# Two-layer attention encoder in float32: 632 TensorE transposes replaced by VectorE 32x32 transposes and a trip through HBM

## The edit

VectorE transposes in blocks of 32x32. For a group of q, k or the next layer's input (eight 128x128 squares) and for a head (four squares of probabilities, two of the gate), one VectorE transpose turns all 32x32 blocks into a staging tile. SyncE then writes four stores, each of 32 partitions, into a scratch tensor in HBM, and ScalarE's queue issues one load that brings the blocks to their places. ScalarE and VectorE split from the landed tile in SBUF. Three PSUM tiles are gone (their space is unused), the landing and staging tiles overlay others, the bias has one buffer instead of two, and the steps of a head are stretched.

```diff
-Q_ROUNDS = {"A": (5, 6), "C": (3, 4)}
-BQ_ROUNDS, BK_ROUNDS = (1, 2), (3, 4)
-HEAD_STEP = {"A": 7, "B": 5, "C": 5}
+QB = 32
+NQ = P // QB
+HEAD_X = 3 * TT
+TURN_X = TT * HB
+TURN_AT = {"k_norm": (3,), "A": (3,), "k": (0,), "C": (0,), "qk": (0, 3), "h": (0, 3)}
+SP_LEAD = 7
+FETCH_AFTER, SPLIT_AFTER = 2, 4
+HEAD_STEP = {"A": 8, "B": 5, "C": 5}
-TO_PROBS, TO_PT, TO_GT, TO_PV, TO_Y, TO_REST = 1, 3, 4, 5, 6, 7
+TO_PROBS, TO_TURN, TO_FETCH, TO_PT, TO_PV, TO_Y, TO_REST = 1, 2, 4, 5, 7, 7, 8
...
+    head_turn = nc.dram_tensor("head_turn", [NQ, QB, NQ, HEAD_X * QB], F32, kind="Internal").ap()
+    group_turn = nc.dram_tensor("group_turn", [2, NQ, QB, NQ, TURN_X * QB], F32, kind="Internal").ap()
...
+            def put_head(p, i):                      # SyncE
+                sp.wait_ge(head_turned, p.batch * HB + i + 1)
+                for q in range(NQ):
+                    rows = slice(q * QB, (q + 1) * QB)
+                    sp.dma_start(head_turn[:, :, q].rearrange("j a n -> a j n"),
+                                 head_stage[rows].rearrange("p j x r -> p j (x r)")).then_inc(head_out, 16)
...
+                i = head_at(p, b, TO_FETCH)          # ScalarE
+                    act.wait_ge(head_out, 16 * NQ * (h + 1))
+                        act.wait_ge(y_split, h)
+                    nc.scalar.dma_start(flat(head_land), head_turn.rearrange("j a q n -> (j a) (q n)")) \
+                        .then_inc(head_in, 16)
                 i = head_at(p, b, TO_PT)
-                    act.wait_ge(pt_filled, h + 1)
-                    nc.scalar.activation(probsT_hi[:], tr_ps[:], ACT.Copy).then_inc(pt_hi_ready, 1)
+                    act.wait_ge(head_in, 16 * (h + 1))
+                    nc.scalar.activation(headT_hi[:, :, :2 * TT], head_land[:, :, :2 * TT], ACT.Copy) \
+                        .then_inc(pt_hi_ready, 1)
...
+                    columns = head_stage[:].rearrange("p j x r -> p x j r")     # VectorE, at TO_TURN
+                    nc.vector.transpose(columns[:, :2 * TT], probs[:].rearrange("p t (k j r) -> p (t k) j r", k=TT, j=NQ))
...
+                    nc.vector.transpose(columns[:, 2 * TT:], zb[:, :, i * HD:(i + 1) * HD].rearrange("p t (j r) -> p t j r", j=NQ)) \
+                        .then_inc(head_turned, 1)
...
+            def turn(p, k):                          # VectorE, a group; put_turn stores it, ScalarE loads it
+                nc.vector.transpose(stage[:].rearrange("p j x r -> p x j r"),
+                                    source[:].rearrange("p t (h j r) -> p (t h) j r", h=HB, j=NQ)).then_inc(turned, 1)
...
                 i = head_at(p, b, TO_PT)             # TensorE
-                    for kt in range(TT):
-                        for t in range(TT):
-                            last = nc.tensor.transpose(tr_ps[:, kt, t * P:(t + 1) * P],
-                                                       probs[:, t, kt * P:(kt + 1) * P], ident[:])
                 i = head_at(p, b, TO_GT)
-                    for t in range(TT):
-                        last = nc.tensor.transpose(o_ps[:, 1, t * P:(t + 1) * P], zb[:, t, i * HD:(i + 1) * HD], ident[:])
                 i = head_at(p, b, TO_PV)
                     for kt in range(TT):
-                        last = three_passes(o_ps[:, 0], hi[:, kt, cols], lo[:, kt, cols], probsT_hi[:, kt],
-                                            probsT_lo[:, kt], kt == 0, kt == TT - 1)
+                        keys = [by_tokens(tile[:, :, kt:2 * TT:TT]) for tile in (headT_hi, headT_lo)]
+                        last = three_passes(o_ps[:].rearrange("p (t q r) -> p t q r", t=TT, q=NQ), hi[:, kt, cols],
+                                            lo[:, kt, cols], keys[0], keys[1], kt == 0, kt == TT - 1)
...
-                    for k, dst, m in rounds_at(p, b):
-                        heads_round(p, k, zb if p.side == "qk" and dst == "k" else za, m)
```

More of the change, by code:

```diff
@@ L118, in __init__ @@
         self.batch0, self.x_batch0, self.v0 = batch, x_batch, v
-        self.x_uses = {"none": 0, "k_norm": 2, "k": 2, "A": 2, "B": 0, "C": 2, "qk": 4, "h": 4}[side]
+        self.x_uses = {"none": 0, "k_norm": 1, "k": 1, "A": 1, "B": 0, "C": 1, "qk": 2, "h": 2}[side]
     def at(self, i):
@@ L197, in kv_head, with turns_at @@
     return {"A": p.batch, "B": None, "C": p.batch - (8 if p.batch0 < 12 else 12)}[p.side]
[L200 to L208, removed]
+def turns_at(p, b):
+    return [k for k, step in enumerate(TURN_AT.get(p.side, ())) if step == b]
 def ahead(p, b):
@@ L229, in build @@
 def build(nc, x, x_cols, w_in_ab, w_out_ab, w_in_c, w_out_c, norm_cols, q_norm, k_norm, final_w, bias_b, sinks,
-          ident_c, cos_c, sin_c, neg_dist_c, slopes_c, out):
+          cos_c, sin_c, neg_dist_c, slopes_c, out):
     weights = {"in_ab": w_in_ab, "out_ab": w_out_ab, "in_c": w_in_c, "out_c": w_out_c}
@@ L260, in build @@
         zb, _ = place("zb", [P, TT, GRP], F32)
[L261 to L264, removed]
+        qT_hi, q_at = place("qT_hi", [P, TURN_X, P], F32R)
+        qT_lo, _ = place("qT_lo", [P, TURN_X, P], F32R)
+        kT_hi, k_at = place("kT_hi", [P, TURN_X, P], F32R)
+        kT_lo, k_lo_at = place("kT_lo", [P, TURN_X, P], F32R)
         v_hi, _ = place("v_hi", [P, TT, GRP], F32R)
@@ L269, in build @@
         probs, p_at = place("probs", [P, TT, SEQ], F32)
-        probsT_hi, _ = place("probsT_hi", [P, TT, SEQ], F32R)
-        probsT_lo, _ = place("probsT_lo", [P, TT, SEQ], F32R)
-        y, _ = place("y", [P, SEQ], F32)
         table, t_at = place("table", [P, 4, TT, HD], F32)
-        ident, _ = place("ident", [P, P], F32)
+        top[0] -= TT * HD * 4
+        headT_hi, headT_at = place("headT_hi", [P, NQ, HEAD_X, QB], F32R)
+        headT_lo, land_at = place("headT_lo", [P, NQ, HEAD_X, QB], F32R)
         norm_w, _ = place("norm_w", [P, 2, KC], F32)
@@ L300, in build @@
         swap, _ = place("swap", [P, TT, GRP], F32, at=q_at)
+        head_stage, _ = place("head_stage", [P, NQ, HEAD_X, QB], F32, at=headT_at)
+        head_land, _ = place("head_land", [P, NQ, HEAD_X, QB], F32, at=land_at)
+        landing, _ = place("landing", [P, NQ, TURN_X, QB], F32, at=headT_at)
+        q_stage, _ = place("q_stage", [P, NQ, TURN_X, QB], F32, at=q_at)
+        k_stage, _ = place("k_stage", [P, NQ, TURN_X, QB], F32, at=k_at)
+        h_stage, _ = place("h_stage", [P, NQ, TURN_X, QB], F32, at=k_lo_at)
         norm_bc, _ = place("norm_bc", [P, 2, HD], F32, at=p_at)
-        bias, _ = place("bias", [P, 2, TT, SEQ], F32, at=t_at)
+        bias, _ = place("bias", [P, TT, SEQ], F32, at=t_at)
         dist, _ = place("dist", [P, TT, SEQ], F32, at=t_at)
@@ L308, in build, with k_of @@
         sc_ps = ctx.enter_context(nc.psum_tensor("sc_ps", [P, TT, SEQ], F32))
-        tr_ps = ctx.enter_context(nc.psum_tensor("tr_ps", [P, TT, SEQ], F32))
-        o_ps = ctx.enter_context(nc.psum_tensor("o_ps", [P, TT, SEQ], F32))
-        x_ps = ctx.enter_context(nc.psum_tensor("x_ps", [P, 2, SEQ], F32))
+        o_ps = ctx.enter_context(nc.psum_tensor("o_ps", [P, SEQ], F32))
+        flat = lambda tile: tile[:].rearrange("p a x r -> p (a x r)")
+        by_tokens = lambda ap: ap.rearrange("p q t r -> p t q r")
+        gateT = by_tokens(head_land[:, :, 2 * TT:])
+        q_of = lambda tile, i, t: tile[:, t * HB + i]
+        def k_of(tile, kv):
+            heads = tile[:].rearrange("p (t h) n -> p t h n", t=TT)
+            return heads[:, :, kv] if isinstance(kv, int) else \
+                heads[:, :, bass.ds(kv, 1)].rearrange("p t a n -> p t (a n)")
         def sem(name):
@@ L323, in build @@
         raw_loaded = [sem(f"raw_loaded{k}") for k in range(RING)]
[L324 removed]
+        bias_loaded = sem("bias_loaded")
         dist_loaded = sem("dist_loaded")
@@ L350, in build @@
         roped = sem("roped")
-        x_filled = sem("x_filled")
+        turned = sem("turned")
+        turn_out = sem("turn_out")
+        turn_in = sem("turn_in")
         x_hi = sem("x_hi")
-        x_drained = sem("x_drained")
+        x_split = sem("x_split")
         scored = sem("scored")
@@ L378, in build, with turn_tiles @@
         TABLE_STEPS, ROPE_STEPS = 8, 9
+        def turn_tiles(p, k):
+            if p.side == "h":
+                return (za, zb)[k], (k_stage, h_stage)[k], None, None
+            if p.side in ("k_norm", "k") or k == 1:
+                return (za, zb)[k], k_stage, kT_hi, kT_lo
+            return za, q_stage, qT_hi, qT_lo
         block = ctx.enter_context(nc.Block())
@@ L408, in load_bias, with put_turn @@
                 head = (p.batch - 4) * HB + i
[L409 to L414, removed]
+                sp.wait_ge(maxima, maxima_after("B", p.batch * HB + i - 1))
                 src = bias_b[bass.ds(head, 1)].rearrange("a (t p) k -> p (a t) k", p=P)
-                sp.dma_start(bias[:, i % 2], src).then_inc(bias_loaded[i % 2], 16)
+                sp.dma_start(bias[:], src).then_inc(bias_loaded, 16)
+            def put_turn(p, k):
+                sp.wait_ge(turned, p.x0 + k + 1)
```

(178 more changed lines are left out.)

31 lines of the change are left out of this document (10 added, 21 removed).

## The computation

```python
h = rms_norm(x, wn[0]); z = h @ w_in_ab            # 4096 x 11264
qa, ka, va, qb, kb, vb, gate = split_cols(z, ...)  # A: 16 heads of 128, 4 kv heads; B: 16 heads
qa, ka = axial_rope(rms_norm(qa)), axial_rope(rms_norm(ka))
oa = softmax(qa @ ka.T * scale) @ va               # per head, 256 x 256
ob = softmax(qb @ kb.T * scale + bias) @ vb        # 2-D window given by the bias
x = x + (concat(oa, ob) * silu(gate)) @ w_out_ab
h = rms_norm(x, wn[1]); q, k, v, gate = split_cols(h @ w_in_c, ...)   # C: 32 heads, 8 kv heads
oc = softmax_with_sink(q @ k.T * scale - slope * dist) @ v            # window of 128
x = x + (oc * silu(gate)) @ w_out_c
return rms_norm(x, final_norm_w)
```

## Where the time went without the edit

| | |
|---|---|
| time, median of 3 runs | 2900.94 us (2899.44 to 2901.31) |
| the profiled execution: its time, its span | 2900.93 us, 2899.2 us |
| granted TensorE clock, mean | 0.997 of full |
| busy: TensorE, its weight loads, VectorE, ScalarE | 2877.8 (99%), 2389.9 (82%), 1609.2 (56%), 1345.0 (46%) us |
| DMA: packets, bytes, share of the weight queue | 287112, 554.30 MB, 63.0% |
| TensorE transposes: probabilities, gate, others | 256, 128, 248 (184 + 64) |
| ScalarE split of probabilities, VectorE remainder, mean | 598 ns, 688 ns |

### Profiler output for the unedited kernel

How to read it: one execution, slowest core, us unless ns; L and a number is a source line. 1 busy time by engine, 2 the same in 40 slices (tenths; PEclk the granted TensorE clock), 3 DMA queues, 4 the chain that set the end, 5 groups by cost and what they waited for, 6 DMA issues and landing times.

```text
span 2899.2 us, 38398 instructions
## 1 busy us (share of the span) xinstructions
PE 2877.8 (99%) x13313; PEld 2389.9 (82%) x13313; DVE 1609.2 (56%) x1933; ACT 1345.0 (46%) x1738; POOL 14.7 (1%) x13
## 2 busy tenths in 40 slices
PE   9999999999999999999999999999999999999997
PEld 7888888888888888888888888888888888888886
DVE  7655666545545455455555445556554655565554
ACT  5444455445444454444444445544544455443333
POOL 0000000000000000000000000000000000000000
PEclk9999999999999999999999999999999999999999
DMA  9665555666666666666666666655666555576665
GB/s 332 191 186 171 175 176 167 176 193 190 182 200 178 188 190 181 199 193 218 217 205 208 198 196 177 175 173 169 179 180 191 168 174 179 173 255 195 192 194 167
DMA packets 287112, 554.30 MB, mean 191 GB/s; under 512 B 17552, under 2 KB 22800, under 8 KB 286992
## 3 DMA queue, kind: packets, MB, share of 16 engines
q1 hardware_dynamic: 286704, 552.14, 63.0%
q10 hardware_dynamic: 288, 0.52, 0.1%
HBM read 544.21 MB, written 8.39 MB: 191 GB/s over the span
## 4 chain that ended last, share of the span: by engine, by line
PE 54%; issue 44%; DVE 1%; ACT 0%; DMA 0%; SPq 0%; POOLq 0%; POOL 0%; ACTq 0%; DVEq 0%
PE proj L963 17%; PE proj L965 17%; PE proj L964 17%; PE x_ps L1023 1%; PE tr_ps L1047 0%; PE o_ps L965 0%; PE sc_ps L965 0%; PE o_ps L964 0%; PE o_ps L963 0%; PE sc_ps L964 0%; PE sc_ps L963 0%; DVE w_lo L658 0%; PE o_ps L1057 0%; DMA xT<-in_x_cols 0%; ACT x_fin L647 0%
## 5 line engine op out<-in xcount | busy, mean ns | idle before, releaser
L658 DVE TENSOR_TENSOR w_lo<-raw,w_hi 128x1024 fp32r<-128x1024 f32 x990 | 1212.3, 1225 | 1121.0 <-ACT w_hi L543 1114.3
L543 ACT ACTIVATE w_hi<-raw 128x1024 fp32r<-128x1024 f32 x990 | 1048.2, 1059 | 935.0 <-PE proj L965 793.9
L963 PE MATMUL proj<-w_hi,h_hi 128*128 128x512 f32 x2940 | 1162.3, 395 | 3.9 <-DVE w_lo L694 3.2
L965 PE MATMUL proj<-w_hi,h_lo 128*128 128x512 f32 x2940 | 1147.6, 390 | 0.0
L964 PE MATMUL proj<-w_lo,h_hi 128*128 128x512 f32 x2940 | 1145.7, 390 | 0.0
L965 PEld LDWEIGHTS proj<-w_hi,h_lo 128*128 128x128 f32 x2940 | 552.1, 188 | 118.9
L963 PEld LDWEIGHTS proj<-w_hi,h_hi 128*128 128x128 f32 x2940 | 552.7, 188 | 112.7 <-DVE w_lo L694 3.6
L964 PEld LDWEIGHTS proj<-w_lo,h_hi 128*128 128x128 f32 x2940 | 553.3, 188 | 108.6
L963 PE MATMUL proj<-w_hi,y_hi 128*128 128x512 f32 x1024 | 401.6, 392 | 0.0
L965 PE MATMUL proj<-w_hi,y_lo 128*128 128x512 f32 x1024 | 398.9, 390 | 0.0
L964 PE MATMUL proj<-w_lo,y_hi 128*128 128x512 f32 x1024 | 398.6, 389 | 0.0
(11 more groups left out here) (118 smaller groups left out, 1103.6 us busy)
## 6 DMA issues: line engine op xcount, KB each, us to landing
raw<-in_w_in_ab SPq DMA_DIRECT2D x415, 512.0 KB, 3.7
raw<-in_w_in_c SPq DMA_DIRECT2D x320, 512.0 KB, 4.0
raw<-in_w_out_ab SPq DMA_DIRECT2D x128, 512.0 KB, 3.7
raw<-in_w_out_c SPq DMA_DIRECT2D x128, 512.0 KB, 4.2
x_in<-in_x SPq DMA_DIRECT2D x8, 512.0 KB, 7.8
bias<-in_bias_b SPq DMA_DIRECT2D x16, 256.0 KB, 3.8
x_fin<-x_residual SPq DMA_DIRECT2D x4, 1024.0 KB, 8.8
xT<-in_x_cols SPq DMA_DIRECT2D x6, 512.0 KB, 6.9
```

The source lines that it names most:

```text
L543: nc.scalar.activation(w_hi[:, slot], raw[:, slot], ACT.Copy).then_inc(hi_ready, 1)
L658: nc.vector.tensor_tensor(w_lo[:, slot], raw[:, slot], w_hi[:, slot].bitcast(F32), ALU.subtract) \
L963: nc.tensor.matmul(dst, hi, r_hi, start=start, stop=False)
L965: return nc.tensor.matmul(dst, lo, r_hi, start=False, stop=stop)
```

## A guess before measuring

TensorE was taken to bound the kernel throughout: 2900.9 us less 69.5 us for 632 transposes gives about 2831, plus 7 us for remaining stalls. Predicted: 2838 us, range 2824 to 2900.

## Timing with the edit

Run time went up by 11.0%.

The changed kernel takes 3219.82 us (median of 4 runs, 3217.72 to 3223.82) against 2901.12 us: 1.1098 times the time before, with a 95% interval of 1.1085 to 1.1111. The forecast was 2838 us, faster. The transposes did leave TensorE (13313 matmul records became 12681, which is 632 fewer), yet the span grew by 316.7 us.

The account below looks back on a forecast made before the run.

Parts of the forecast that it names:

- What bounds the kernel, and what leaves TensorE: TensorE bounds the kernel throughout; removing 632 transposes at 0.11 us each takes 69.5 us off it.
- The cost of the trip itself: A head's store 5.2 us, load 4.0 us and two splits of about 0.65 us: 10.5 us in all.
- four blocks, 11.0 us: Time from the store's issue to the product with v: four blocks of 12 x 0.23 us, against a 10.5 us trip.
- most of that is absorbed: ScalarE's store stall delays weight splits, but each block is split 8.3 us before use; 7 us added for remaining stalls.
- The stall for the stores: ScalarE, which normally waits on TensorE, stalls for the store some 4 us per head, delaying the weight splits.
- The rival that was named: Small store packets lengthen the round trip 2.5 us; TensorE waits about 2 us per head: 2959 us; slower had chance 0.19.

## Looking back

### Why the prediction was wrong

**The main cause.** The change put each head's trip through HBM into a loop with little room left: the rest of it takes about 12 of the 15 us that TensorE needs for a head. ScalarE and VectorE serve the heads and the weights in one fixed order, and ScalarE waits on the spot for the four stores (6.24 us in one head of the windowed attention C) and then for the load (2.39 us). Until then it splits no weights and does not begin the next head's exponentials, and the next head's stores need those. A head therefore takes one whole turn of this loop, 20.7 us in that head of C, and TensorE stands before the product with v. With the load made independent of the stores, and all transposes and transfers kept, heads came 15.1 us apart and the time was 2916.9 instead of 3219.8 us.

**What bounds the kernel, and what leaves TensorE: right.** The prediction saw TensorE as the bound and took 0.11 us from it for each transpose, 69.5 us in all, and this held. Six transposes of a head were worth 0.7 us in the run without the store's wait (15.1 instead of 15.8 us between heads), and a pair that loses eight of them and gains no wait went from 88.0 to 87.0 us.

**The cost of the trip itself: right, even a little high.** It was put at 10.5 us from the stores' issue to the ready remainder; the trace shows 9.9 us in the median of the 64 heads, with a median of 3.4 us for a store and 3.6 us for a load.

**The step that failed: "four blocks, 11.0 us" of time until the product, and "most of that is absorbed" because a weight block is split three blocks ahead.** Both figures are of a ScalarE and VectorE that run at their full lead over TensorE. That lead is a stock, and the prediction spent it once, while the change spends it at every head. The stall for the stores was put at some 4 us per head and came to 4.6 us on average, but the stall for the load (2.3 us on average) was left out; in the head of C they are 8.6 us of standing still. The rest of that head's loop, in which ScalarE and VectorE mostly take turns (weight split, remainder, maxima, exponentials, next split, transposes), takes another 12 us, so nothing is left to win the lead back.

The trace shows the stock run out. The very first head has exactly 11.0 us from the stores' issue until TensorE comes to the product, and no wait; over all heads the median is 6.3 us, and in the head of C it is 5.1 us (4.87 us of wait in 10.0 us). Before the change ScalarE began a weight block in the median 7.9 us ahead of its product, and the remainder was ready 5.6 us ahead; in one pair with C's heads this falls from 5.6 us at the pair's start to 0.1 us, and without the store's wait it stays at 3.3 us or more. The share of busy time, 46% on ScalarE, said nothing of this: the stalls show as idle.

Three runs bear this out. Stores issued one block earlier took 129 us off, 97 of them in the pairs with heads, 1.5 us a head. A split put behind the next head's softmax took 113 us off, and in addition letting SyncE issue the load, with a trip of the same length, another 103 us. So it is the place of the wait in the order, more than the trip's length, that costs. The Trainium skill says in Perfetto Trace Analysis, section Tensor Engine Instruction (MATMUL, LD_WEIGHTS), that ScalarE and VectorE are strict FIFO while TensorE can pull weight loads ahead; the trace agrees, as the weight split that had its data stood 6.24 us behind a wait for a head's stores.

**The rival that was named was the right one in kind, wrong in mechanism and size.** It had a trip made longer by small packets and a wait of 2 us per head, 2959 us. The packets were not slow (the whole trip took 9.9 us, where the prediction had put 10.5 us); the wait and what followed it came to 303 / 64 = 4.7 us per head.

**Two terms were missing.** The groups were given no cost of their own, yet with the heads back on TensorE and only the groups through HBM the kernel took 2962.6 us, 63 us more than before, as ScalarE waits for their stores in the same way. And matmuls behind a wait ran at half the granted clock (0.43 instead of 0.23 us from one to the next): TensorE worked 207 us at that clock, which is about 104 of the 317 us. So here a wait of TensorE cost more than its length.

### What to carry to other kernels

Before moving work from a busy engine to a path with a round trip, follow one item through the program order of every engine that waits for it, and add up one whole turn until the same point of the next item: that period, not the busy shares or the lead of a single item, must stay below the bottleneck's time per item. Put the wait for a transfer on a queue that has nothing else to do, or behind the next item's work, and keep the in-order engine that feeds the bottleneck free of it. Price each wait of TensorE with the slower clock that may follow, as it did here.

### What the runs showed of the hardware

A store of 96 KB (32 partitions, pieces of 768 bytes) took 3.4 us and a load of 384 KB 3.6 us, hardly less than 512 KB of weights (4.0 us): here the trip's length was not in its bytes. The Trainium skill says in DMA: Bandwidth & Descriptors, section Latency and other measured facts, that the receipt round trip to the memory makes up most of a transfer's fixed cost; that the size hardly counts here agrees with it; which part of the trip it is, no run here shows. SyncE took 1.90 us to issue four such stores. VectorE's transpose of 128x512 float32 in 32x32 blocks took 0.69 us, no more than the subtraction of the same size, and matmuls that read strips of 32 elements started 0.12 us apart for 256 columns, as before.

The clock of TensorE went to its lower level, 1.2 GHz, in 54 short stretches, 263 us in all, most of them next to a wait of TensorE of 2.3 to 5.6 us, usually the one before a product with v; in one C pair the mean granted clock was 0.94, where the same pair had 1.00 before and 1.00 again without the store's wait. The windows of that pair, after (us from the span's start, length, then busy us and instructions of each engine, granted clock, DMA share, GB/s):

```profile
2021.70:2137.80 116.10, 100.04 (x433) 81.50 (x432) 60.41 (x83) 48.02 (x70) 0.00 (x0) 0.94 0.60 180
```

and without the store's wait:

```profile
1879.00:1974.60 95.60, 93.16 (x434) 77.75 (x433) 60.45 (x83) 48.17 (x70) 0.00 (x0) 1.00 0.70 219
```

TensorE was idle for 16 us of the first window and 2.4 us of the second, with the same work in both.
